# Three convolution feed-forward layers on x times norm weights, with the norm's factor applied at eviction

## What was changed

In the three convolution layers the up products work on `x` times the norm's weights, without the norm's factor. ScalarE writes `h_hi` straight from `x`, VectorE `h_lo` straight from `x`. For the first two up units TensorE first does the products with `h_hi`, then the sums of the squares, then the products with `h_lo` of both units, with the broadcast of the factor between them. GpSimd adds the squares of six blocks and of two, so that TensorE sums two blocks and not five. The eviction of each up unit moves from ScalarE to VectorE, which multiplies by `rstd` on the way; ScalarE makes `acc` from `zs`. VectorE's steps are reordered over two up units, and `g_lo` of `ffn0` and `ffn1` moves to GpSimd, while `w_lo` of their down units stays on VectorE.

```diff
         dve_alone = ("ffn0", "ffn1")
+        dve_glo = ()
+        scaled = ("ffn0", "ffn1", "ffn6")
...
 
+        def scaled_order(tag, ks):
+
+            return (0, 1, 4, 5, 6, 2, 3, 7) if tag in scaled and tag == "ffn6" else range(ks)
+
+        def scaled_act(act, tag, eps, gain, prev_last):
+
+            for q, (k, n) in enumerate(square_tiles(tag, KD)):
+                act.wait_ge(*after(f"dve:{STAGES[STAGES.index(tag) - 1]}.res{q}"))
+                for b in range(k, k + n) if tag != "ffn6" or q not in (1, 3) else () if q == 1 else (6, 2, 3):
+                    if tag == "ffn6" and b == 2:
+                        act.wait_ge(unit_done, prev_last + 1)
+                    act.activation(h_hi[:, b], x[:, b], ACT.Copy, scale=gain(b)).then_inc(*step(f"act:{tag}.hi{b}"))
+                act.activation(hf[:, k:k + n], x[:, k:k + n], ACT.Square).then_inc(*step(f"act:{tag}.sq{q}"))
+            act.activation(root[:, 2:3], eps_at[eps], ACT.Sqrt)
+
+        def scaled_pool(pool, tag):
+
+            for name, a, b, waits in (("pair0", 0, 1, ("act:{}.sq0",)), ("pair1", 2, 3, ("act:{}.sq1",)),
+                                      ("quad", 0, 2, ("pool:{}.pair0", "pool:{}.pair1")), ("pair2", 4, 5, ("act:{}.sq2",)),
+                                      ("six", 0, 4, ("pool:{}.quad", "pool:{}.pair2")), ("pair3", 6, 7, ("act:{}.sq3", "act:{}.sq4"))):
+                for w in waits:
+                    pool.wait_ge(*after(w.format(tag)))
+                pool.tensor_tensor(hf[:, a], hf[:, a], hf[:, b], ALU.add).then_inc(*step(f"pool:{tag}.{name}"))
+
+        def scaled_pe_sums(pe, tag):
+
+            for k, w in ((0, "six"), (6, "pair3")):
+                pe.wait_ge(*after(f"pool:{tag}.{w}"))
+                done = token_sums(pe, ps[6], k, lambda c: slice(c, c + 1), ones[:, 0:1], int(k == 0), k == 6)
+            done.then_inc(*step(f"pe:{tag}.ss"))
+
+        def scaled_units(pe, tag, n):
+
+            if tag == "ffn1":
+                pe.wait_ge(*after("dve:dil.res4"))
+            for u in range(2):
+                pe.wait_ge(lo_ready[(n + u) % SLOTS], (n + u) // SLOTS + 1)
+                for k in scaled_order(tag, KD):
+                    if u == 0:
+                        pe.wait_ge(*after(f"act:{tag}.hi{k}"))
+                    for b in range(2):
+                        c, o = (2 * k + b) * P, ps[u][:, b * T:(b + 1) * T]
+                        pe.matmul(o, w_hi[:, (n + u) % SLOTS, c:c + P], h_hi[:, k], start=b == 0 and k == 0, stop=False,
+                                  skip_group_check=True)
+                        pe.matmul(o, w_lo[:, (n + u) % SLOTS, c:c + P], h_hi[:, k], start=False, stop=False,
+                                  skip_group_check=True)
+            scaled_pe_sums(pe, tag)
+            for u in range(2):
+                for k in range(KD):
+                    if u == 0 and k % 2 == 0:
+                        pe.wait_ge(*after(f"dve:{tag}.lo{k // 2}"))
+                    for b in range(2):
+                        c, o = (2 * k + b) * P, ps[u][:, b * T:(b + 1) * T]
+                        done = pe.matmul(o, w_hi[:, (n + u) % SLOTS, c:c + P], h_lo[:, k], start=False,
+                                         stop=b == 1 and k == KD - 1, skip_group_check=True)
+                done.then_inc(unit_done, 1)
+                if u == 0:
+                    norm_pe_over(pe, tag)
+
+        def scaled_dve(dve, tag, gain):
+
+            for q in range(4):
+                for b in (2 * q, 2 * q + 1):
+                    dve.wait_ge(*after(f"act:{tag}.hi{b}"))
+                    done = dve.scalar_tensor_tensor(out=h_lo[:, b], in0=x[:, b], scalar=gain(b), in1=h_hi[:, b],
+                                                    op0=ALU.mult, op1=ALU.subtract)
+                done.then_inc(*step(f"dve:{tag}.lo{q}"))
+
         def square_tiles(tag, kb):
...
         def norm_banks(tag):
-            return (2, 3) if tag in ("mla.kv", "mla.q") else (4, 7) if tag in ("ffn1", "ffn5") else (0, 7) if tag in STAGES else (6, 7)
+            return (6, 7) if tag in scaled else (2, 3) if tag in ("mla.kv", "mla.q") else (4, 7) if tag in ("ffn1", "ffn5") else (0, 7) if tag in STAGES else (6, 7)
...
             def up(m, n, i):
+                if name in scaled and m < 2:
+                    if m == 0:
+                        scaled_units(pe, name, n)
+                    return
                 if m >= 2:
...
+                if name in scaled:
+                    act.wait_ge(z_free, zbase[name] + m + 1 + i * 2)
+                    if 22 * c + m >= 2:
+                        act.wait_ge(g_done, 22 * f + m - 1 + i * 2)
...
+                    if 22 * c + m >= 2 and name not in scaled:
                         act.wait_ge(taps_done, 4 * (22 * c + m - 1) + i * 8)
-                    act.activation(zs[:, e], ps[e][:].rearrange("p (a b) -> p a b", a=2), ACT.Copy)
+                    if name not in scaled:
+                        act.activation(zs[:, e], ps[e][:].rearrange("p (a b) -> p a b", a=2), ACT.Copy)
                     for half in range(2):
-                        done = act.activation(acc[:, e, half], ps[e][:, half * T:(half + 1) * T], ACT.Identity,
+                        src = zs[:, e, half] if name in scaled else ps[e][:, half * T:(half + 1) * T]
+                        done = act.activation(acc[:, e, half], src, ACT.Identity,
                                               scale=vat("fcw" + name[3:], 88 + 22 * half + m + i * 2),
                                               bias=vat("fcb" + name[3:], 22 * half + m + i * 2))
-                    done.then_inc(z_free, 1)
+                    if name in scaled:
+                        done.then_inc(acc_done, 1)
+                    else:
+                        done.then_inc(z_free, 1)
...
@@ -839,7 +929,20 @@
                 if conv:
                     c = nconv[name]
                     k = 4 * (22 * c + m)
-                    dve.wait_ge(z_free, zbase[name] + m + 1 + i * 2)
+                    if name in scaled:
+                        if m == 0:
+                            dve.wait_ge(*after(f"act:{name}.over"))
+                        dve.wait_ge(unit_done, n + 1 + i * 3)
+                        dve.tensor_tensor(zs[:, e], ps[e][:].rearrange("p (a b) -> p a b", a=2), by_block(rstd[:], 2),
+                                          ALU.mult).then_inc(z_free, 1)
+                        if m % 2 == 0:
+                            products(m, i)
+                        else:
+                            gate(m - 1, i)
+                            lo(dve, n - 1 + SLOTS, i)
+                        dve.wait_ge(acc_done, 22 * scaled.index(name) + m + 1 + i * 2)
+                    else:
+                        dve.wait_ge(z_free, zbase[name] + m + 1 + i * 2)
...
+                if name in scaled:
+                    if m % 2 == 1:
+                        if m < KF - 1:
+                            lo(dve, n + SLOTS, i)
+                        gate(m, i)
+                    return
                 if m % 2 == 0:
                     lo(dve, n + SLOTS, i)
+                gate(m, i)
+                if m % 2 == 1 and m < KF - 1:
+                    lo(dve, n + SLOTS, i)
+                if name in dve_glo:
+                    dve.wait_ge(ghi_done, 22 * f + m + 1 + i * 2)
+                    dst, src = (g_lo[:, m], g_hi[:, m]) if isinstance(i, int) else (g_lo[:, m + 2 * i], g_hi[:, m + 2 * i])
+                    dve.tensor_tensor(dst, gf[:, e], src, ALU.subtract).then_inc(glo_done, 1)
+                products(m, i)
+
+            def gate(m, i):
+                e = m % 2
                 dve.wait_ge(silu_done, 22 * f + m + 1 + i * 2)
                 if 22 * f + m >= 2:
                     dve.wait_ge(glo_done, 22 * f + m - 1 + i * 2)
                 if conv:
-                    dve.wait_ge(taps_done, k + 4 + i * 8)
+                    dve.wait_ge(taps_done, 4 * (22 * nconv[name] + m) + 4 + i * 8)
                 val = acc[:, e, 1] if conv else ps[e][:, T:2 * T]
                 dve.tensor_tensor(gf[:, e], val, sil[:, e], ALU.mult).then_inc(g_done, 1)
-                if m % 2 == 1 and m < KF - 1:
-                    lo(dve, n + SLOTS, i)
-                if name in dve_alone:
-                    dve.wait_ge(ghi_done, 22 * f + m + 1 + i * 2)
-                    dst, src = (g_lo[:, m], g_hi[:, m]) if isinstance(i, int) else (g_lo[:, m + 2 * i], g_hi[:, m + 2 * i])
-                    dve.tensor_tensor(dst, gf[:, e], src, ALU.subtract).then_inc(glo_done, 1)
+
+            def products(m, i):
                 if name in MOD_FIRST and m % 2 < MOD_EACH[name]:
                     if not isinstance(i, int):
...
             def down(j, n, i):
-                if j < 9:
+                if j < 9 and name not in dve_alone:
                     lo(pool, n + SLOTS, i)
             ffn_order(pool, name, up, down)
...
                 for i, s in enumerate(STAGES):
+                    if s in scaled:
```

(45 more changed lines are left out.)

## What the kernel has to compute

```python
def rmsnorm(x, g):
    xf = x.astype(jnp.float32)
    y = xf * lax.rsqrt(jnp.mean(xf * xf, axis=-1, keepdims=True) + RMS_EPS)
    return (y * g.astype(jnp.float32)).astype(x.dtype)
...
def conv_glu_ffn(h, w_up, conv_w, conv_b, w_down):   # h is the rmsnorm of x
    z = h @ w_up
    z1 = shift_prev(z)
    z2 = shift_prev(z1)
    z = conv_w[0] * z2 + conv_w[1] * z1 + conv_w[2] * z + conv_b
    gate, val = jnp.split(z, 2, axis=-1)
    return (jax.nn.silu(gate) * val) @ w_down
```

## Baseline

| | before |
|---|---|
| time, median of 3 runs | 2146.91 us (2144.81 to 2169.43) |
| span of the profiled execution | 2150.0 us |
| TensorE matmul busy | 2122.7 us (99%) |
| VectorE busy | 1437.0 us (67%) |
| ScalarE busy | 1158.6 us (54%) |
| GpSimd busy | 477.9 us (22%) |
| share of the chain that ended last | PE 91%, DVE 3%, ACT 3%, issue 1%, POOL 1% |
| L290, `w_lo` of 128x2048 on VectorE | x272, mean 2294 ns |
| L290, the same on GpSimd | x51, mean 4703 ns |
| L894, `g_lo` on GpSimd | x110, mean 1457 ns |
| L844, a convolution step on VectorE | x132, mean 488 ns |

### One profiled run, no edit

How to read it: one execution, slowest core, us unless ns; L and a number is a source line. 1 busy time by engine, 2 the same in 40 slices (tenths; PEclk the granted TensorE clock), 3 DMA queues, 4 the chain that set the end, 5 groups by cost and what they waited for, 6 DMA issues and landing times.

```text
span 2150.0 us, 47664 instructions
## 1 busy us (share of the span) xinstructions
PE 2122.7 (99%) x19346; PEld 2057.3 (96%) x19346; DVE 1437.0 (67%) x1972; ACT 1158.6 (54%) x1579; POOL 477.9 (22%) x254
## 2 busy tenths in 40 slices
PE   9999999999999999999999999999999999999998
PEld 8989999999999999988999999997999999999998
DVE  5666888657887899756899766567523454557554
ACT  6624655656666444664544544466544554556565
POOL 0030000100000355131354344310144400001443
PEclk9999999999999999998999999999999999999999
DMA  7223666444675787542788588644355453444552
GB/s 273 86 29 147 234 253 234 161 153 168 250 271 187 289 336 302 213 155 97 272 326 314 214 307 310 243 171 151 138 195 185 174 209 139 154 161 177 190 192 107
DMA packets 64391, 438.95 MB, mean 204 GB/s; under 512 B 7127, under 2 KB 9848, under 8 KB 12170
## 3 DMA queue, kind: packets, MB, share of 16 engines
q1 hardware_dynamic: 60480, 430.75, 54.0%
q10 hardware_dynamic: 3786, 6.38, 1.3%
HBM read 434.49 MB, written 2.62 MB: 203 GB/s over the span
## 4 chain that ended last, share of the span: by engine, by line
PE 91%; DVE 3%; ACT 3%; issue 1%; POOL 1%; DMA 0%; POOLq 0%; DVEq 0%
PE ps L346 25%; PE ps L348 25%; PE ps L347 25%; PE ps L360 1%; PE ps L368 1%; PE ps L362 1%; PE ps L1674 1%; PE ps L491 1%; PE ps L388 1%; ACT w_hi L284 1%; PE ps L390 1%; PE ps L389 1%; POOL hf L475 1%; PE ps L484 1%; PE ps L1696 1%
## 5 line engine op out<-in xcount | busy, mean ns | idle before, releaser
L346 PE MATMUL ps<-h_hi,w_hi 128*128 128x256 f32 x3412 | 956.3, 280 | 2.2 <-DVE h_lo L2442 1.3
L347 PE MATMUL ps<-h_lo,w_hi 128*128 128x256 f32 x3412 | 949.9, 278 | 0.0
L348 PE MATMUL ps<-h_hi,w_lo 128*128 128x256 f32 x3412 | 949.8, 278 | 0.0
L290 DVE TENSOR_TENSOR w_lo<-ring,w_hi 128x2048 fp32r<-128x2048 f32 x272 | 623.7, 2294 | 375.9 <-ACT w_hi L284 371.9
L284 ACT ACTIVATE w_hi<-ring 128x2048 fp32r<-128x2048 f32 x334 | 639.1, 1914 | 147.3 <-PE ps L348 142.7
L346 PEld LDWEIGHTS ps<-h_hi,w_hi 128*128 128x128 f32 x3412 | 644.6, 189 | 9.3 <-issue 6.5
L348 PEld LDWEIGHTS ps<-h_hi,w_lo 128*128 128x128 f32 x3412 | 644.9, 189 | 0.0
L347 PEld LDWEIGHTS ps<-h_lo,w_hi 128*128 128x128 f32 x3412 | 644.0, 189 | 0.2
L346 PE MATMUL ps<-g_hi,w_hi 128*128 (+1 forms) x1232 | 342.1, 278 | 1.6 <-POOL g_lo L894 0.9
L347 PE MATMUL ps<-g_lo,w_hi 128*128 (+1 forms) x1232 | 341.8, 277 | 0.0
L348 PE MATMUL ps<-g_hi,w_lo 128*128 (+1 forms) x1232 | 341.8, 277 | 0.0
(11 more groups left out here) (475 smaller groups left out, 2534.0 us busy)
## 6 DMA issues: line engine op xcount, KB each, us to landing
ring<-in_weights SPq DMA_DIRECT2D x334, 1024.0 KB, 4.8
mix<-in_modw SPq DMA_DIRECT2D x72, 1024.0 KB, 4.8
bias_rows<-below_mix ACTq DMA_DIRECT2D x1, 1536.0 KB
mix<-in_c_ssd ACTq DMA_DIRECT2D x1, 1536.0 KB, 8.1
x<-in_x SPq DMA_DIRECT2D x2, 512.0 KB, 3.8
ring<-in_weights SPq DMA_DIRECT2D x2, 512.0 KB, 6.5
mix<-in_c SPq DMA_DIRECT2D x2, 512.0 KB, 5.6
mix<-bias_rows ACTq DMA_DIRECT2D x1, 1024.0 KB, 8.4
```

The lines of the kernel that those rows point to most:

```text
L290: dve.tensor_tensor(w_lo[:, n % SLOTS], ring[:, n % SLOTS], w_hi[:, n % SLOTS], ALU.subtract).then_inc(lo_ready[n % SLOTS], 1)
L346: pe.matmul(o, w[0], a_hi, start=first, stop=False, **kw)
L347: pe.matmul(o, w[0], a_lo, start=False, stop=False, **kw)
L348: return pe.matmul(o, w[1], a_hi, start=False, stop=last, **kw)
```

## On the chip

The kernel now needs 1.4% more time.

Against runs of the kernel before on the same chip the changed kernel takes 1.0138 times as long (95% interval 1.0103 to 1.0172). Its six runs lie between 2177.21 and 2193.73 us, median 2183.62; six runs of before lie between 2144.81 and 2169.84, median 2162.50. The ratio is taken over the runs in the chip's faster state alone, so it is not the ratio of the two medians, which is 1.0098 (21 us).

What follows compares the result with a forecast made beforehand. TensorE was taken to bound the kernel, with matmuls busy 99% of the span. Terms of -11 + 15 + 5 + 6 gave +15 us, two thirds kept, for 2157 us, range 2134 to 2178.

Steps and rivals of the forecast that it cites:

- the starts: Start of ffn0, ffn1 and ffn6: most of the roughly 4.4 us wait before the first up product goes, together about 11 us.
- the turns: ffn0 and ffn1: VectorE's turn of about 17.5 us exceeds TensorE's, losing 5 and 10 us over eight turns.
- the ends: Last unit of each layer: longer path to g_lo, by gate, w_lo and GpSimd's g_lo; about 2 us each, 6 together.
- discount: On the whole sum of +15 us: two thirds kept, since ScalarE may reach w_hi earlier.
- The main cause: ffn0 and ffn1: odd unit's gate comes last, ScalarE then makes g_hi and w_hi, VectorE idles about 2.5 us a turn.
- the first turns: First turn of the layers: slack is spent because units 0 and 1 end later and close together; about 5 us in all.
- The other side: Whole kernel: if VectorE keeps pace and only the starts count, the time is 2136 us; no separate chance given.

## Looking back

### Why the prediction was right in its direction and wrong in its size

The prediction was 2157 us for a kernel then measured at 2146.91, that is 10 us slower, with a range of 2134 to 2178 us. Measured is 2183.62 us, above that range, and 1.4% or 30 us slower than runs of before. The cause it named is the one that acts. What failed are sizes in its sum: the starts, put at a gain of 6 us and measured at 0.4; the turns, put at a loss of 15 us and measured at 19.3; the ends, 6 us against 9.6; and a discount of 5 us that nothing in the runs bears out. In the two traces the stretches sum to 33.2 us, 23.2 more than forecast; these four make 18.5 of it, and the other 4.7 is a slower pace of TensorE in `ffn6` that also comes without the change.

**The main cause, right.** In `ffn0` and `ffn1` VectorE makes all `w_lo`, and its turn over three units became longer than TensorE's. The new order puts the odd unit's gate last. ScalarE can make `g_hi` only then, and the down unit's `w_hi` after it, and VectorE idles 2.39 us each turn. VectorE's turn is 17.77 us, against 16.96 and 16.32 us of TensorE before. It was forecast at 17.5, with 14.5 us of work (14.8 in the trace) and a wait of 2.5 us. With the gate alone moved ahead of the `w_lo` next to it, the work unchanged, the turn fell to 16.60 us and the time from 1.0138 to 1.0051 times the kernel before. So some 19 of the 30 us are this wait, by the intervals 8 to 30; in the traces the turns of the two layers fell from 285.6 to 267.6 us, by 18. The forecast for the loss in the turns was 15 us; the traces show 19.3.

**The starts, wrong in size.** The prediction took 11 us off for the gap ahead of the three layers and added 5 for the first turns, a gain of 6 us. Counted up to the second down unit the gain is 0.4 us in the three layers together. The gap itself was priced about right: from the last product of the stage before to the last product of the first two up units the layers take 3.5, 1.9 and 4.0 us less than before, 9.5 in all. It is the first turns that were priced too low: from there to the second down unit they take 3.0, 3.7 and 2.4 us more, 9 in all and not 5. The first two units are done later and close together. The factor, the evictions, the gates and the two `w_lo` then queue behind one another, and what the start had given goes back in waits of 0.6 to 2.1 us between matmuls, most for `w_lo` and one of 1.4 us for `g_lo`. This is the longest, in `ffn0` of the kernel after:

```profile
229.15 0.38 PE L349 MATMUL ps<-h_hi,w_hi 128*128 128x256 f32 x1 [1.85 <-DVE w_lo L293]
```

The first products of `ffn1` also wait for the last residual, a gap of 1.13 us. That the queue is the cause is read from the traces; no run changed the first turns alone.

**The ends, too small.** For the last unit 2 us a layer were forecast, 6 in all; the traces show 4.4, 3.8 and 1.4, in all 9.6. The last down unit of `ffn1` waits for GpSimd's `g_lo`, at the end of eviction, the other unit's gate, a `w_lo` of 2.3 us, convolution, silu, gate and `g_hi`:

```profile
706.26 0.28 PE L351 MATMUL ps<-g_hi,w_lo 128*128 128x256 f32 x1
709.31 0.58 PE L349 MATMUL ps<-g_hi,w_hi 128*128 128x256 f32 x1 [2.77 <-POOL g_lo L1012]
709.69 0.41 PE L350 MATMUL ps<-g_lo,w_hi 128*128 128x256 f32 x1
709.90 0.41 PE L351 MATMUL ps<-g_hi,w_lo 128*128 128x256 f32 x1
```

These are matmuls of the kernel after. The gap between starts is 3.05 us, where it was 0.83 before, and behind it the matmuls stand 0.21 us apart and not 0.12, for 2.8 us. The window of this place, after its length and PE's busy time, shows a granted clock of 0.79:

```profile
706.00:714.00 8.00, 5.22 (x32) 0.79 0.41 132
```

So for a part of it TensorE ran at the lower of its two levels, 1.2 GHz. The end of `ffn0` shows the same behind a pause of 3.67 us. That of `ffn6`, behind one of 2.16 us, does not: there the granted clock is 1.00. In the trace of before, it is 1.00 at the ends of `ffn0` and `ffn1`. The prediction had left out that these pauses can be followed by slow products.

With the vector products of `ffn0` and `ffn1` cut to 8 of 1024 columns the turn was TensorE's own 16.33 us, and the kernel still took 1.0049 times the one before (1.0012 to 1.0086). So something is lost outside the turns, most likely about 0.5%. That the ends hold it is read from the traces, where they are 7.5 us longer than before and the first parts 3.1 us shorter. No run took the ends alone away, and a more frequent slow pace of TensorE in the changed kernels is not excluded.

**The discount, wrong.** The sum came to +15 us and was cut to +10, in case ScalarE reached `w_hi` earlier. It could not: the order of its program is fixed, and the wait was 2.29 to 2.40 us in every turn of both layers.

**The step left out.** That GpSimd's `g_lo` and VectorE hold each other up was not in the sum. It costs VectorE about 0.5 us a turn, which is in its busy time of 14.8 us a turn, where 14.5 were forecast. With `g_lo` on VectorE again the turn was 17.98 us and not shorter, so the move to GpSimd is no cause of the loss.

**The other side** was 2136 us, if VectorE kept pace and only the starts counted. It did not come, even where VectorE kept pace (the kernel with the short vector products): there the first parts gave 3.1 us and not 11, and the ends took more than that.

### What to carry to other kernels

Where an engine fills the gaps of another, add up its turn with its waits, not its busy time: VectorE was busy 85% of its window and still set the pace. Put the step that another engine needs as early as its inputs allow, and behind it the long step that needs nothing, so that the way there and back is covered; one such swap was worth about 0.9% here. A gap taken away at the start of a stage is a gain only if what feeds the next units is early as well: follow it for two turns, and price the last unit of the stage too.

### What the runs showed of the hardware that was not expected

TensorE showed two paces at a full granted clock. Products of the same shape stand 0.113 us apart in some stretches and 0.118 in others. A stretch can last a whole layer. The pace mostly changes where TensorE pauses, but not only: in the kernel with the short vector products it changed at 308 us, in `ffn0`, between matmuls that stood no more than 0.125 us apart. `ffn4`, whose code is the same in all kernels, shows it, first in the kernel before, then in the kernel with the change in `ffn6` alone:

```profile
1240.00:1380.00 140.00, 140.00 (x1191) 140.00 (x1190) 91.87 (x110) 58.98 (x57) 62.97 (x25) 1.00 0.82 304
```

```profile
1240.00:1380.00 140.00, 140.00 (x1237) 140.00 (x1237) 128.96 (x110) 61.12 (x59) 65.99 (x25) 1.00 0.81 306
```

The granted clock is 1.00 in both, and 1191 matmuls against 1237 fit into 140 us. That is worth 6.7 us for the layer (191.5 against 184.8 us between the same two steps), as much as many a change. What decides the pace is open. It is the +4.7 us in the turns of `ffn6` above and the reason why TensorE's turn was 16.96 us in `ffn0` and 16.32 in `ffn1`. The runs of one kernel spread by over 1% (2144.81 to 2169.84 us before); how much of that is the pace is not shown, as each kernel has one trace.

GpSimd and VectorE held each other up where both read two operands from SBUF. `g_lo` on GpSimd takes 0.74 us alone and 2.02 us when it starts beside a `w_lo` of VectorE, in the kernel after:

```profile
270.82 0.74 POOL L1012 TENSOR_TENSOR g_lo<-gf,g_hi 128x256 f32 x1 [4.83 <-ACT g_hi L910]
281.73 2.02 POOL L1012 TENSOR_TENSOR g_lo<-gf,g_hi 128x256 f32 x1 [10.17 <-ACT g_hi L910]
```

It ends at 283.75, 0.6 us after VectorE's `w_lo` has (280.88 to 283.16), and VectorE's next two steps, from 283.08, take 1.35 us and not 0.88; with `g_lo` on VectorE they took 0.87. The Trainium skill, in "SBUF — State Buffer", section "SBUF: two separate sides", calls the port pair that the two share an exclusive lock, and says that the one that starts second blocks fully. The trace agrees: first GpSimd waits for the whole `w_lo`, then VectorE for the rest of `g_lo`.

The windows of `ffn4` above show it too, in VectorE's 91.87 us of busy time against 128.96 for the same 110 steps. A step of 128x4 of VectorE lasts 0.16 us where it starts just before GpSimd's `w_lo`, and 4.24 us where it starts 0.42 us behind it. First the kernel before, then the one with the change in `ffn6` alone:

```profile
1278.24 0.16 DVE L738 TENSOR_TENSOR mod<-m_sum,vec 128x4 f32 x1 [0.26 <-DVE m_sum L732]
1278.25 4.63 POOL L290 TENSOR_TENSOR w_lo<-ring,w_hi 128x2048 fp32r<-128x2048 f32 x1 [2.50 <-ACT w_hi L284]
```

```profile
1274.43 4.64 POOL L293 TENSOR_TENSOR w_lo<-ring,w_hi 128x2048 fp32r<-128x2048 f32 x1 [2.07 <-ACT w_hi L287]
1274.85 4.24 DVE L814 TENSOR_TENSOR mod<-m_sum,vec 128x4 f32 x1 [0.26 <-DVE m_sum L808]
```

It cost TensorE nothing there: the layer with the long steps is the faster one.
